# Inverting eight unit triangular matrices on smaller TensorE tiles, and re-ordering the small matmuls beside three projections

## What was changed

- The first level is one product and one update over all 8 matrices, of the 16 columns in each 32 that the first of two blocks holds (64 columns for each matrix).
- TensorE's transpositions of X are gone. VectorE transposes X once, in blocks of 32x32, after the first level.
- The second level works on 32x32 tiles of TensorE, at the tile positions given; it also makes the transposed product for one of its blocks, so that no transposition follows. The third level has its 64x64 tiles as before, for all 8 matrices in one group.
- VectorE's masked copies and subtractions follow these shapes.
- The rows of the running sum `gc` come from eight transpositions of its columns at the half of the sixth projection, in place of eight matmuls (`prefix_row`) ahead of it; the sums of squares go behind that projection; the scores `qk` go to the half of the eighth. ScalarE's and VectorE's work is re-ordered to suit.

```diff
+    def firsts(block):
+
+        return block.rearrange("p (i n) -> p i n", i=4)[:, :, 0:BASE]
...
-        def product(i, between=None):
-            if i >= 2:
-                pe.wait_ge(inv_x, l * 2 * LEVELS + (i - 1))
-            if i:
-                pe.wait_ge(inv_c, l * 2 * LEVELS + i)
-            for q in range(4):
-                m_ = 4 * (i % 2) + q
+        def product_16():
+            for m_ in range(8):
                 c = 2 * P * (m_ % 2)
-                if i >= TURNS:
-                    last = nc.tensor.matmul(ps[HALF:P, 0, q * HALF:(q + 1) * HALF], lT[0:HALF, m_ // 2, c + HALF:c + P],
-                                            X[0:HALF, 0, m_, 0:HALF], start=True, stop=True, tile_position=(0, HALF))
-                    continue
...
-                last = nc.tensor.matmul(ps[:, 0, q * P:(q + 1) * P], lT[:, m_ // 2, c:c + P], x_of(m_, 0),
-                                        start=True, stop=True)
+                last = nc.tensor.matmul(ps[:, 0, m_ * HALF:(m_ + 1) * HALF].rearrange("p (i n) -> p i n", i=4),
+                                        lT[:, m_ // 2, c:c + P], firsts(x_of(m_, 0)), start=True, stop=True)
             last.then_inc(inv_p, 1)
-            if between:
...
-                turn(i - 2)
-
-        def turn(i):
-
-
...
-            for q in range(4):
-                last = nc.tensor.transpose(ps[:, 2, q * P:(q + 1) * P], x_of(4 * (i % 2) + q, 0), IDENT)
-            last.then_inc(inv_t, 1)
-
-        def update(i):
-            pe.wait_ge(inv_c, l * 2 * LEVELS + (i + 1))
-            if i:
...
-            for q in range(4):
...
-                last = nc.tensor.matmul(ps[:, 1, q * P:(q + 1) * P], x_of(m_, 1), pm[:, m_, :], start=True, stop=True)
+
+        def update_16():
+            pe.wait_ge(inv_c, 3 * l + 1)
+            for m_ in range(8):
+                last = nc.tensor.matmul(ps[:, 1, m_ * HALF:(m_ + 1) * HALF], x_of(m_, 1), pm[:, m_, 0:HALF], start=True, stop=True)
+            last.then_inc(inv_r, 1)
...
+        def product_32():
+            pe.wait_ge(inv_x, 3 * l + 1)
+            for m_ in range(8):
+                c = 2 * P * (m_ % 2)
+                for r in (0, 64):
+                    first, second = slice(r, r + 32), slice(r + 32, r + 64)
+                    last = nc.tensor.matmul(ps[second, 2, m_ * 32:(m_ + 1) * 32], lT[first, m_ // 2, c + r + 32:c + r + 64],
+                                            X[first, 0, m_, first], start=True, stop=True, tile_position=(r, r + 32))
+            last.then_inc(inv_p, 1)
+
+        def update_32():
+            pe.wait_ge(inv_y, l + 1)
+            pe.wait_ge(inv_c, 3 * l + 2)
+            for m_ in range(8):
+                o = slice(m_ * 32, (m_ + 1) * 32)
+                for r in (0, 64):
+                    first, second = slice(r, r + 32), slice(r + 32, r + 64)
+                    last = nc.tensor.matmul(ps[first, 1, o], pm[second, m_, 0:32], X[second, 1, m_, second],
+                                            start=True, stop=True, tile_position=(r + 32, r))
+                    if r == 0:
+                        nc.tensor.matmul(ps[second, 1, o], X[second, 1, m_, second], pm[second, m_, 0:32],
+                                         start=True, stop=True, tile_position=(r + 32, r + 32))
+            last.then_inc(inv_r, 1)
...
+        def product_64():
+            pe.wait_ge(inv_x, 3 * l + 2)
+            for m_ in range(8):
+                c = 2 * P * (m_ % 2)
+                last = nc.tensor.matmul(ps[HALF:P, 0, m_ * HALF:(m_ + 1) * HALF], lT[0:HALF, m_ // 2, c + HALF:c + P],
+                                        X[0:HALF, 0, m_, 0:HALF], start=True, stop=True, tile_position=(0, HALF))
+            last.then_inc(inv_p, 1)
+
+        def update_64():
+            pe.wait_ge(inv_c, 3 * l + 3)
+            for m_ in range(8):
+                last = nc.tensor.matmul(ps[0:HALF, 1, m_ * HALF:(m_ + 1) * HALF], pm[HALF:P, m_, 0:HALF],
+                                        X[HALF:P, 1, m_, HALF:P], start=True, stop=True, tile_position=(HALF, 0))
             last.then_inc(inv_r, 1)
 
...
         def step_2_and_rows():
-            update(2)
-            product(3)
+            update_32()
...
         def step_4():
-            update(4)
-            product(5)
+            update_64()
...
         after(V1, "ld")
         nc.tensor.matmul(ps[:, 5, 0:12], TRIU, ld[:, 0, :], start=True, stop=True)
         nc.tensor.matmul(ps[:, 5, 12:24], ONES, ld[:, 0, :], start=True, stop=False)
-        nc.tensor.matmul(ps[:, 5, 12:24], TRIU, ld[:, 1, :], start=False, stop=True)
-        for h in range(H):
-            prefix_row(3 + h // 2, (h % 2) * SEQ, ld[:, 0, h:h + 1], ld[:, 1, h:h + 1])
+        nc.tensor.matmul(ps[:, 5, 12:24], TRIU, ld[:, 1, :], start=False, stop=True).then_inc(T1.done("cums"), 1)
+
+        def turned_g():
+            after(A1, "gc")
+            rows_of(gc, "rows_g")
+
+        project(5, turned_g)
         after(A1, "sq")
         for c in range(4):
             for tile in range(TILES):
...
         last.then_inc(T1.done("sums"), 1)
-        project(5)
 
...
         after(A1, "gc")
         head_scores("kk", 3, cv[:, 2:4, :], kb)
-        head_scores("qk", 0, cv[:, 2:4, :], cv[:, 0:2, :])
-        project(7)
-
-        after(V1, "aT")
+        project(7, lambda: head_scores("qk", 0, cv[:, 2:4, :], cv[:, 0:2, :]))
+
+        after(V1, "lT")
         after(G1, "rf2")
...
-        product(0)
+        product_16()
...
-        project(11, step_0)
-
-        update(1)
-        product(2)
+        project(11, update_16)
+
+        product_32()
...
         project(12, step_2_and_rows)
 
-        update(3)
-        product(4)
+        product_64()
...
         project(13, step_4)
 
-        update(5)
...
@@ -1747,13 +1745,14 @@
         hi(5)
         evict(3)
         evict(4)
-        after(T1, "sums")
+        after(T1, "cums")
         nc.scalar.activation(gc, ps[:, 5, 0:24].rearrange("p (a b) -> p a b", a=2), ACT.Copy).then_inc(A1.done("gc"), 1)
+        hi(6, (0,))
+        after(V1, "dec_g")
+        nc.scalar.activation(dT, dT, ACT.Exp).then_inc(A1.done("dec_g"), 1)
         after(V1, "rs")
         nc.scalar.activation(rn, rn, ACT.Sqrt).then_inc(A1.done("root"), 1)
-        hi(6)
-        after(V1, "dec_g")
-        nc.scalar.activation(dT, dT, ACT.Exp).then_inc(A1.done("dec_g"), 1)
+        hi(6, (1,))
         evict(5)
         hi(7)
...
+        def masked_16():
+            v.wait_ge(inv_p, 3 * l + 1)
+            lev = firsts(K(C_MT + 4 * P))
+            nc.vector.tensor_tensor(pm[:, :, 0:HALF].rearrange("p m (i n) -> p m i n", i=4),
+                                    ps[:, 0, :].rearrange("p (m i n) -> p m i n", m=8, i=4),
+                                    over(lev, [P, 8, 4, BASE], 1), ALU.mult).then_inc(inv_c, 1)
+
+        def updated_16():
+            v.wait_ge(inv_r, 3 * l + 1)
+            x4 = X[:, 0, :, :].rearrange("p m (i n) -> p m i n", i=4)[:, :, :, 0:BASE]
+            nc.vector.tensor_tensor(x4, x4, ps[:, 1, :].rearrange("p (m i n) -> p m i n", m=8, i=4),
+                                    ALU.subtract).then_inc(inv_x, 1)
+            v.wait_ge(inv_x, 3 * l + 1)
+            nc.vector.transpose(X[:, 1, :, :].rearrange("p m n -> p (m n)"),
+                                X[:, 0, :, :].rearrange("p m n -> p (m n)")).then_inc(inv_y, 1)
+
+        def copied_32():
+            v.wait_ge(inv_p, 3 * l + 2)
+            for r in (32, 96):
+                last = nc.vector.tensor_copy(pm[r:r + 32, :, 0:32], ps[r:r + 32, 2, 0:SEQ].rearrange("p (m n) -> p m n", m=8))
+            last.then_inc(inv_c, 1)
+
+        def updated_32():
+            v.wait_ge(inv_r, 3 * l + 2)
+            for part, z, c in ((slice(32, 64), 0, slice(0, 32)), (slice(0, 32), 1, slice(32, 64)), (slice(64, 96), 1, slice(96, P))):
+                last = nc.vector.tensor_scalar(X[part, z, :, c], ps[part, 1, 0:SEQ].rearrange("p (m n) -> p m n", m=8),
+                                               -1.0, None, ALU.mult)
+            last.then_inc(inv_x, 1)
+
+        def copied_64():
+            v.wait_ge(inv_p, 3 * l + 3)
+            nc.vector.tensor_copy(pm[HALF:P, :, 0:HALF], ps[HALF:P, 0, :].rearrange("p (m n) -> p m n", m=8)).then_inc(inv_c, 1)
+
+        def updated_64():
+            v.wait_ge(inv_r, 3 * l + 3)
+            nc.vector.tensor_scalar(X[0:HALF, 1, :, HALF:P], ps[0:HALF, 1, :].rearrange("p (m n) -> p m n", m=8),
+                                    -1.0, None, ALU.mult).then_inc(inv_x, 1)
 
...
+        after(A1, "gc")
+        after(T1, "rows_g")
+        decays(3, 0, dT, gc, ALU.subtract, ALU.min).then_inc(V1.done("dec_g"), 1)
+        lo(6, (0,))
         after(T1, "sums")
-        after(A1, "gc")
         nc.vector.tensor_scalar(rn.rearrange("p a b -> p (a b)"), ps[:, 5, 32:48], EPS, None,
                                 ALU.add).then_inc(V1.done("rs"), 1)
-        decays(3, 0, dT, gc, ALU.subtract, ALU.min).then_inc(V1.done("dec_g"), 1)
```

(76 more changed lines are left out.)

## The program it belongs to

```python
SEQ, CHUNK, GDN_HEADS, DEPTH = 256, 64, 4, 2
def gated_deltanet(q, k, v, gate, beta_raw, a_raw, ...):
    q = l2norm(q) * 64 ** -0.5; k = l2norm(k)
    gc = jnp.cumsum(heads_to_chunks(g), axis=-1)
    decay = masked_decay(gc)                 # exp(gc_i - gc_j) for j <= i, else 0
    kb = kc * bc                             # bc = sigmoid(beta_raw)
    lower = jnp.einsum('nbhcd,nbhmd->nbhcm', kb, kc) * decay * (1.0 - eye)
    t_mat = lax.linalg.triangular_solve(eye + lower, eye, left_side=True, lower=True, unit_diagonal=True)
    u = t_mat @ (vc * bc)
    w = t_mat @ (kb * jnp.exp(gc)[..., None])
    attn = jnp.einsum('nbhcd,nbhmd->nbhcm', qc, kc) * decay
    ...                                      # scan over the 4 chunks
```

## Where the time went without the edit

| | before |
|---|---|
| median time of 3 runs | 2116.46 us |
| the profiled execution: its own time / the span | 2117.29 us / 2115.0 us |
| TensorE matmuls busy | 2084.4 us, 99% |
| TensorE weight loads busy | 1816.5 us, 86% |
| VectorE busy | 1659.2 us, 78% |
| ScalarE busy | 1195.0 us, 57% |
| GpSimd busy | 89.0 us, 4% |
| granted TensorE clock | 0.998 |
| share of the chain that ended last: TensorE / VectorE / ScalarE | 89% / 5% / 3% |

### One profiled run, no edit

How to read it: one execution, slowest core, us unless ns; L and a number is a source line. 1 busy time by engine, 2 the same in 40 slices (tenths; PEclk the granted TensorE clock), 3 DMA queues, 4 the chain that set the end, 5 groups by cost and what they waited for, 6 DMA issues and landing times.

```text
span 2115.0 us, 33366 instructions
## 1 busy us (share of the span) xinstructions
PE 2084.4 (99%) x12271; PEld 1816.5 (86%) x12282; DVE 1659.2 (78%) x2197; ACT 1195.0 (57%) x1619; POOL 89.0 (4%) x132
## 2 busy tenths in 40 slices
PE   8999999999999999999999999999999999999997
PEld 7888998888888889988888888988888888988886
DVE  6887797888788878878878777877777667877657
ACT  5556566555655565655556546565456455656544
POOL 0000210000000013000000000100000000100000
PEclk9999999999999999999999999999999999999999
DMA  8775432776587644247747765428764545443553
GB/s 321 290 293 186 168 107 80 285 274 255 197 308 278 243 162 135 101 181 299 275 179 295 278 250 216 140 83 321 293 263 162 190 178 218 160 140 140 198 188 149
DMA packets 68341, 448.37 MB, mean 212 GB/s; under 512 B 13600, under 2 KB 16288, under 8 KB 17824
## 3 DMA queue, kind: packets, MB, share of 16 engines
q1 hardware_dynamic: 68256, 447.20, 57.2%
HBM read 444.82 MB, written 2.36 MB: 211 GB/s over the span
## 4 chain that ended last, share of the span: by engine, by line
PE 89%; DVE 5%; ACT 3%; DMA 1%; issue 1%; POOL 0%; SPq 0%; DVEq 0%; ACTq 0%
PE ps L281 28%; PE ps L289 14%; PE ps L426 13%; PE ps L432 7%; PE ps L403 5%; PE ps L310 3%; PE ps L352 1%; PE ps L264 1%; PE ps L270 1%; PE ps L358 1%; PE ps L265 1%; PE ps L353 1%; PE ps L370 1%; PE ps L371 1%; PE ps L375 1%
## 5 line engine op out<-in xcount | busy, mean ns | idle before, releaser
L242 DVE TENSOR_TENSOR w_lo<-raw,w_hi 128x1024 fp32r<-128x1024 f32 x646 | 781.6, 1231 | 233.5 <-ACT w_hi L237 232.8
L237 ACT ACTIVATE w_hi<-raw 128x1024 fp32r<-128x1024 f32 x646 | 667.4, 1050 | 333.6 <-DMA raw<-in_g 128.7
L281 PE MATMUL ps<-hT,w_hi 128*128 128x512 f32 x2688 | 657.0, 391 | 0.3
L281 PEld LDWEIGHTS ps<-hT,w_hi 128*128 128x128 f32 x2688 | 493.1, 188 | 98.1 <-ACT w_hi L237 2.0
L289 PEld LDWEIGHTS ps<-hT,w_lo 128*128 128x128 f32 x2688 | 344.6, 191 | 13.2
L289 PE MATMUL ps<-hT,w_lo 128*128 128x256 f32 x2688 | 348.7, 283 | 0.0
L426 PE MATMUL ps<-w_hi,act_hi 128*128 128x512 f32 x608 | 187.7, 390 | 0.0
L426 PE MATMUL ps<-w_hi,act_lo 128*128 128x512 f32 x608 | 187.3, 389 | 0.0
L2322 DVE SCALAR_TENSOR_TENSOR arena<-arena,cond 128x1024 f32<-128x1024 f32 x144 | 168.5, 1220 | 1.1 <-DMA arena<-in_w_ada 1.1
L432 PE MATMUL ps<-w_lo,act_hi 128*128 128x512 f32 x608 | 162.6, 389 | 0.0
L432 PEld LDWEIGHTS ps<-w_lo,act_hi 128*128 128x128 f32 x608 | 114.1, 188 | 23.8
(11 more groups left out here) (410 smaller groups left out, 2709.5 us busy)
## 6 DMA issues: line engine op xcount, KB each, us to landing
raw<-in_u SPq DMA_DIRECT2D x88, 1024.0 KB, 4.9
raw<-in_d SPq DMA_DIRECT2D x88, 1024.0 KB, 6.9
raw<-in_g SPq DMA_DIRECT2D x87, 1024.0 KB, 4.9
arena<-in_w_ada SPq DMA_DIRECT2D x48, 1536.0 KB, 7.6
raw<-in_w_in SPq DMA_DIRECT2D x54, 1024.0 KB, 4.9
raw<-in_w_out SPq DMA_DIRECT2D x16, 1024.0 KB, 4.9
rows<-in_rows SPq DMA_DIRECT2D x12, 1024.0 KB, 9.0
arena<-in_con SPq DMA_DIRECT2D x1, 1344.0 KB, 11.0
```

The costliest lines, as they stand in the source:

```text
L237: nc.scalar.activation(hi_of(B, j)[:, 0:width], raw[:, slot, half * UNIT:half * UNIT + width], ACT.Copy).then_inc(unit_hi, 1)
L242: nc.vector.tensor_tensor(lo_of(B, j)[:, 0:width], raw[:, slot, half * UNIT:half * UNIT + width], hi_of(B, j)[:, 0:width].bitcast(F32), AL ...
L281: last = nc.tensor.matmul(o, h_[:, k, c], hT[:, :, 4 * half + k, :], start=(half == k == 0), stop=stop and k == 3)
```

## Expected

TensorE was taken to bound the kernel where the change acts; 3.5 us saved a layer, 7 us for two, less 2 to 3 us of new waits, gave 2111.8 us, from 2107.5 to 2116.0 us.

## On the chip

The edit hardly moved the run time (+0.42%).

The changed kernel takes 2125.48 us (median of 6 runs, 2122.0 to 2128.78) against 2116.43 us before (6 runs, 2115.4 to 2116.9): ratio 1.0042, 95% interval 1.0032 to 1.0053. It is slower, where 2111.8 us was forecast. The profiled execution took 2125.11 us, with a span of 2123.3 us (2115.0 us before).

A forecast was written before the change was run, and what follows sets the result against it.

The forecast's parts named there:

- TensorE alone sets the time where the change acts: Both first mixers: TensorE busy all but a fraction of a microsecond, so the time follows the length of its own stream.
- the sum: TensorE's stream, one layer: 7.1 - 3.6 + 1.8 + 2.7 - 0.9 - 3.6 = 3.5 us less, 7 us for two.
- VectorE's smaller work: Where the change acts: VectorE's saving of a few microseconds matters only where it ends a wait.
- The price of 32x32 records: 40 added matmuls on 32x32 tiles: 80 records at an estimated 0.045 us each, 3.6 us a layer.
- tiles at several positions overlap: Matmuls on small tiles: records of two tile positions start together at 864.46 us, so such matmuls overlap.
- The new waits in the seventh projection: Unit rows wait for VectorE's bk, its chain starting only behind the sixth projection; scores kk wait behind: 2 to 3 us back.
- The strongest way to the slower side: 32x32 records not overlapping, 0.11 us each, 8.9 us a layer; with 2 us of waits a layer, about 2124 us.
- The price of the products and updates on 128 rows: First level with half the matmuls costs half: 7.1 us falls to 3.6 us a layer.
- the transpositions: Four groups on TensorE, 0.60 us each with the drain, about 0.44 us without, go: 1.8 us a layer.
- the prefix rows: Eight prefix matmuls of 2.7 us a layer give way to eight transpositions of 0.9 us.

## Afterwards

### Why the prediction was wrong

- **That TensorE alone sets the time where the change acts.** This step failed. It holds only while VectorE, GpSimd and the DMA stay ahead, and the change made TensorE's stream shorter and their results later. The changed kernel took 2125.48 us against 2116.43 us, with 12.2 us of new waits of TensorE in the two layers.
- **The main cause** is one subtraction of VectorE, the second low half of the eighth projection. It now stands behind the score product `lT` (the matrices to be inverted), and no longer ahead of it, and so holds back a 1 MB weight load. The write of `lT`'s blocks stands behind that load in SyncE's queue: it is issued 1.5 us later and lands 2.4 us slower. GpSimd's solve of the 16x16 blocks starts 3.8 us late in the first layer (34.7 us into the stage, 30.9 us before) and 2.2 us late in the second (34.5 and 32.3 us). Its mask, which follows the solve, then holds VectorE's 128x8 operation for 2.6 us (1.1 us before) right ahead of the masked maps, which the scores `qk_m` of another mixer need, and TensorE waits 2.1 and 1.8 us for these. With that subtraction put back ahead of `lT`, and nothing else, the kernel took 2119.0 us: 6.5 of the 9 us.
- **The clock, which the sum didn't hold.** Behind the waits, 2.1 us in one piece or 1.3 and 1.5 us close together, the granted clock was 0.50 (1.2 GHz) for some 3 to 7 us, three times; by busy time and clock that lost some 7.6 us in all. With the same waits filled by useless matmuls the clock stayed at 1.00 and the kernel took 2120.29 us, 5.2 us less than the change.
- **The second place: behind the second level.** TensorE now reaches the product of the third level, and the transposition `xt_s` behind it, ahead of VectorE's results, and waits 1.3 and 1.5 us in each layer. The new inverse alone, without the re-ordered matmuls, shows both waits and took 2118.13 us (2116.99 us before, beside it), no gain. The forecast took VectorE's smaller work for harmless, and didn't follow where its queue stands when TensorE arrives earlier. With the subtraction put back and VectorE's queue re-ordered so that these results come earlier, the kernel took 2112.02 us.
- **The price of 32x32 records** (a matmul in f32 has two) was set at 0.045 us and was 0.022 us (products) and 0.013 us (updates). The work taken off TensorE was about 6.1 us a layer, not 3.5 us; the miss was on the safe side and shows how little the work decided. The direction, that tiles at several positions overlap, was right. The Trainium skill ("TensorEngine Tiling (Array Packing)", section "Tiling Modes") says that different tiles can execute weight loads and matmuls in parallel; 32 records of 32x32 tiles at two positions in 0.69 us agree, as eight records of full tiles take 0.89 us.
- **The new waits in the seventh projection**, of the unit rows for VectorE's chain behind the sums of squares and of the scores `kk` behind them, were put at 2 to 3 us for both layers, and were 2.0 and 1.0 us. This step was right, but these were all the waits that the forecast had, of 12.2 us.
- **The strongest way to the slower side**, about 2124 us, named the wrong thing: 32x32 records that don't overlap and cost 0.11 us each. It came out slower by waits and clock, with the records at a fifth of that price or less.
- The price of the products and updates on 128 rows (7.1 us to 3.5 us, half), of the transpositions (2.0 us, gone) and of the prefix rows (2.7 us to 0.8 us) came out as forecast.

What stays open: in the changed kernel 0.8 us, and in the best one (both orders of VectorE mended, 2112.02 us) about 2 us, by which the sum of work, waits and clock misses the span; no run shows where they are. The 1.5 us for which the write stands behind the load in the queue can be read from the trace. That the load also slows the write's landing is inferred from the order of issue and the time to landing (first layer: 3.8 us before, 6.2 us after, 4.1 us with the line put back), not from a run without the load; and the landing varies without it, since in the second layer of the kernel before it took 4.7 us with the load as far ahead.

### What to carry to other kernels

When work is taken off the engine that sets the time, list what it waits for at every later place and how far ahead each result was, since a result that came 1 us early becomes a wait when the stream gets 2 us shorter. Follow what a moved operation frees as well as what it makes (here a slot for a load that stood in the queue ahead of a small transfer on a longer chain). A wait can cost more than itself by the clock behind it (a wait of 2.1 us here was followed by some 3.3 us lost), and filling it with useless matmuls tells in one run about how much of a loss is clock.

### What was not expected of the hardware

- On 32x32 tiles at three positions 48 f32 records took 0.63 us, 0.013 us each; at two positions 32 took 0.69 us. Records of full tiles take 0.11 us each.
- An operation of 1024 elements (128x8) on VectorE lasted 2.61 us beside one of GpSimd, 0.17 us alone. Two reductions on VectorE took 1.80 us beside the same operation of GpSimd in the kernel before, and 1.80 us without it.
- The wait of 1.84 us at the same place in the second layer (836.49 us) left the clock at 1.00, that of 2.12 us in the first (282.33 us) was followed by 1.2 GHz. With the subtraction put back, the waits of 1.3 and 1.5 us stood in both layers, and were followed by 1.2 GHz in the second only. The six runs of the change spread over 6.8 us, those of the kernel before over 1.5 us, and the mean granted clock of the run goes with the time: 0.997 at 2122.0 us, 0.993 at 2128.78 us.
